# Transposed softmax weights in three parts, one load in the place of two of them, and low weights on VectorE

### Which function is being tuned?

```python
h = h + 0.5 * swiglu(rmsnorm(h, norm_ffn1), gate1, up1, down1)      # D_FF = 2816
u = rmsnorm(h, norm_mix)
(gq, gk, gv, gr, glr, dq, dk, dv, iq, ik, iw, ga, gb) = split_in(u @ w_in)
y_a = gla_mixer(gq, gk, gv, gr, glr, w_lr, b_lr, gla_norm)          # 4 heads
y_b = dsa_mixer(dq, dk, dv, iq, ik, iw, rel_bias)                   # 8 heads, top-k keys
merged = sigmoid(ga) * (y_a @ w_up_a) + sigmoid(gb) * (y_b @ w_up_b)
h = h + merged @ w_out
h = h + 0.5 * swiglu(rmsnorm(h, norm_ffn2), gate2, up2, down2)
return rmsnorm(h, norm_final)[:, 16:]
```

### Which lines change?

`pT` becomes three tiles of 128x4x256, one for each group of readers, and `weighted` reads its part as it lies. The third of the region that the last group reads stays, and the other two become one more late region, `parts`, into which the last load `fd5` goes, free after the second group of `weighted` and issued ahead of `f1g0`. Tiles of the second feed-forward part (`h2s`, `x2T`, `fs`) move out of that region. In the main stage the low weights of chunks 4 to 86 are made by VectorE, each after an evacuation; GpSimd makes chunk 3 and chunks 87 to 96. One semaphore (`eps_ok`) is dropped for another that comes later on the same engine.

```diff
@@ -90,6 +90,7 @@
 G_MISC = len(STREAM)
 STREAM += [("misc",)] + [("gk", _h) for _h in range(GH)]
 G_END = len(STREAM)
+G_POOL = G_MISC - KT + 3
 K_OF = [i for n in PARTS for i in range(n)]
 RAW, SPLIT = 3, 3
 
@@ -109,7 +110,7 @@
 EARLY_EVERY, EARLY_FROM = 2, 8
 
 LATE = {"gla": LOAD["dv0"], "bias": LOAD["dv1"], "rows": LOAD["ub1"], "tokens": LOAD["f1g0"],
-        "values": LOAD["f0g0"]}
+        "values": LOAD["f0g0"], "parts": LOAD["fd5"]}
 
 SLOT, BEFORE = [], []
 for _s in range(len(LOADS)):
@@ -252,12 +253,14 @@
         u = put("u", [P, KT, NT])
         P0 = C0 + 4 * RCOLS
         put = region(P0, Z0)
-        pT = put("pT", [P, len(CHUNKS) - 1, ROWS])
+        pT = [put(f"pT{i}", [P, len(CHUNKS) - 1, PART]) for i in range(3)]
         P1 = put.here()
-        put = region(P0, P1)
+        P2 = P0 + 2 * (P1 - P0) // 3
+        x2T = region(R1 + 4 * FT * OWN, Z1)("x2T", [P, KT, OWN])
+        put = region(R2 + 4 * NL * GH * OWN + 4 * BANK)
         h2s = put("h2s", [P, KT, OWN])
-        x2T = put("x2T", [P, KT, OWN])
-        fs = [put(f"fs{i}", [P, BANK]) for i in range(2)]
+        fs = [put("fs0", [P, BANK]), region(R2 + 4 * BANK)("fs1", [P, BANK])]
+        put = region(P2, P1)
         fa = [put(f"fa{i}", [P, BANK]) for i in range(2)]
         put = region(N0, N1)
         pT0 = put("pT0", [P, ROWS], F32R)
@@ -316,7 +319,7 @@
 
         late = {}
         for n, start, end in (("bias", P1, arena_bytes), ("rows", H0, A0), ("gla", C0, P0), ("tokens", A1, R1),
-                              ("values", Z1, R2)):
+                              ("values", Z1, R2), ("parts", P0, P2)):
             late[n] = region(start, end)(f"late_{n}", [P, min(RCOLS, (end - start) // 4)])
 
         def ring_at(name):
@@ -325,7 +328,7 @@
             return late[s_][:, :] if s_ in late else ring[:, s_, :]
 
         names = """vecs_in consts2 biases w_hi w_lo w_used evac x_hi x_lo squared ss_acc ss_sum rms_ok
-            few_ok spread rstd_ok eps_ok lvl_cast ones_ok anew zh_ok wz_ok mz_ok ukeep_ok um_ok prm_ok ul_ok prm_in pl_ok gnorm_in
+            few_ok spread rstd_ok lvl_cast ones_ok anew zh_ok wz_ok mz_ok ukeep_ok um_ok prm_ok ul_ok prm_in pl_ok gnorm_in
             sig gated gated2 act_hi act_lo line_mm line_ok line_st strip_in uown_g uown_ok u_ok hown_ok iw_mm iw_ok
             z_mm zb_ok iq_ev iqt_mm iqT_ok s_mm s_relu s_acc sum_mm tk tkm mask_ok gq_ev gqt_mm qo_ok softp_ok g_ok
             b_ok bl_ok ek_ok ke_ok bo_ok lvl_d lvl_e lvl_x qe_e qe_ok lv_mm lv_ok az_ok dq_ev dqt_mm dqT_ok wk_mm
@@ -343,7 +346,8 @@
 
 
         late_free = {"bias": (s["lm_ok"], TILES), "gla": (s["lg_first"], 1), "rows": (s["pt_mm"], TILES + 2),
-                     "tokens": (s["zt_mm"], 3 * KT), "values": (s["ring_used"], plain.index("gv1") + 1)}
+                     "tokens": (s["zt_mm"], 3 * KT), "values": (s["ring_used"], plain.index("gv1") + 1),
+                     "parts": (s["zt_mm"], 2 * KT)}
 
         def ring_free(name):
 
@@ -408,7 +412,9 @@
             for t in range(TILES):
                 sp.dma_start(strip[:, t, :], bass.AP(bias_line, t * (AH // TILES) * LINE + OWN - 1,
                                                      [[LINE, AH // TILES], [-1, OWN], [1, NT]])).then_inc(s["strip_in"], 16)
-            for name in LOADS[EARLY:]:
+            for name in LOADS[EARLY:-1]:
+                if LOAD[name] == LATE["tokens"]:
+                    own(LOADS[-1])
                 own(name)
             for c in range(2):
                 sp.wait_ge(s["out_ok"], c + 1)
@@ -427,7 +433,9 @@
             pool.memset(mean[:, :], 1.0 / D).then_inc(s["ones_ok"], 1)
             pool.wait_ge(s["w_lo"], SPLIT)
             pool.wait_ge(s["ss_acc"], KT - 1)
-            for g in range(SPLIT, G_END):
+            lo(SPLIT)
+            pool.wait_ge(s["w_lo"], G_POOL)
+            for g in range(G_POOL, G_END):
                 if g == G_MISC + 2:
                     pool.wait_ge(s["ss_acc"], 2 * KT - 1)
                 lo(g)
@@ -506,7 +514,7 @@
             for m in range(3, KT):
                 first_square(m)
             hi(SPLIT)
-            act.wait_ge(s["eps_ok"], 1)
+            act.wait_ge(s["w_lo"], 1)
             act.activation(rms2[:, :], eps[:, :], ACT.Sqrt)
             act.wait_ge(s["ss_sum"], 1)
             act.activation(rms_few, pb[0:SPAN, 4, 0:SPANS], ACT.Sqrt, bias=eps[0:SPAN, :]).then_inc(s["rms_ok"], 1)
@@ -641,7 +649,8 @@
 
             def weights_T(i, tile, bank, bank0, o):
                 act.wait_ge(s["pt_mm"], i + 1)
-                act.activation(pT[:, :, tile * P:(tile + 1) * P], pb[:, bank, :].rearrange("p (c n) -> p c n", n=P),
+                part, o2 = (1 + tile % 2, tile // 2 * P) if tile < TILES else (0, (tile - TILES) * P)
+                act.activation(pT[part][:, :, o2:o2 + P], pb[:, bank, :].rearrange("p (c n) -> p c n", n=P),
                                ACT.Copy).then_inc(s["pt_ok"], 1)
                 act.activation(pT0[0:3 * STACK, tile * P:(tile + 1) * P], pb[0:3 * STACK, bank0, o:o + P], ACT.Copy)\
                    .then_inc(s["pt_ok"], 1)
@@ -1029,13 +1038,13 @@
             pe.wait_ge(s["ukeep_ok"], 1)
             own_part(GATE_BANKS[2], "gb1", lambda k: ukeep[:, k - KT // 2, :], BANK, 1)
 
-            def weighted(m, bank, rows, out):
+            def weighted(m, bank, part, rows, out):
 
                 pe.matmul(out(pb[:, bank, 0:PART]), utok0[0:3 * STACK, m * P:(m + 1) * P], rows(pT0[0:3 * STACK, :]),
                           start=True, stop=False)
                 for c, (t0, n) in enumerate(CHUNKS):
                     if c:
-                        mm = pe.matmul(out(pb[:, bank, 0:PART]), utok[0:n, c - 1, m * P:(m + 1) * P], rows(pT[0:n, c - 1, :]),
+                        mm = pe.matmul(pb[:, bank, 0:PART], utok[0:n, c - 1, m * P:(m + 1) * P], pT[part][0:n, c - 1, :],
                                        start=False, stop=c == len(CHUNKS) - 1)
                 mm.then_inc(s["zt_mm"], 1)
 
@@ -1054,7 +1063,7 @@
             for m in range(KT):
                 if m >= 2:
                     pe.wait_ge(s["zt_ok"], m - 1)
-                weighted(m, m % 2, lambda x: x[:, AH * OWN:ROWS], lambda x: x)
+                weighted(m, m % 2, 0, lambda x: x[:, AH * OWN:ROWS], lambda x: x)
                 for t in {2: (0, 1), 5: (2, 3)}.get(m, ()):
                     row_T(t)
 
@@ -1102,7 +1111,7 @@
             for half in range(2):
                 for m in range(KT):
                     pe.wait_ge(s["zt_ok"], (half + 1) * KT + m - 1)
-                    weighted(m, m % 2, lambda x: pair_heads(x[:, 0:AH * OWN], half),
+                    weighted(m, m % 2, 1 + half, lambda x: pair_heads(x[:, 0:AH * OWN], half),
                              lambda x: x.rearrange("p (a n) -> p a n", a=2))
                     if (half, m) == (0, 1):
                         pe.wait_ge(s["ya_ok"], 2)
@@ -1250,11 +1259,19 @@
                 dve.wait_ge(s["w_used"], g + 1)
                 dve.tensor_tensor(two(dst), wide(PAIR[g]), two(rstd[:, :]), ALU.mult).then_inc(s["evac"], 1)
 
-            dve.memset(eps[:, :], EPS).then_inc(s["eps_ok"], 1)
+            dve.memset(eps[:, :], EPS)
 
             def lo(g):
+                cols = STREAM[g][3] * P if STREAM[g][0] == "down" else KT * P
                 dve.wait_ge(s["w_hi"], g + 1)
-                dve.tensor_tensor(wl[:, g, :], raw[:, g, :], f(wh[:, g, :]), ALU.subtract).then_inc(s["w_lo"], 1)
+                dve.tensor_tensor(wl[:, g % SPLIT, 0:cols], raw[:, g % RAW, 0:cols], f(wh[:, g % SPLIT, 0:cols]),
+                                  ALU.subtract).then_inc(s["w_lo"], 1)
+
+            def next_lo(g):
+                if g == 1:
+                    dve.wait_ge(s["w_lo"], SPLIT + 1)
+                if 0 < g < G_POOL - SPLIT:
+                    lo(g + SPLIT)
 
             lo(0)
             dve.wait_ge(s["vecs_in"], 16)
@@ -1275,6 +1292,7 @@
                 kind = STREAM[g]
                 if kind[0] == "gate":
                     normed(zg[:, :], g)
+                    next_lo(g)
                     dve.wait_ge(s["sig"], nth + 1)
                     dve.tensor_tensor(g2[:, :], zg[:, :], sg[:, :], ALU.mult).then_inc(s["gated"], 1)
                     dve.wait_ge(s["gated"], nth + 1)
```

### Where does the old version spend its time?

The page is one execution under the profiler, slowest core; times in us unless marked ns, Lnnn a source line. Parts: engine busy times, 40 slices in busy tenths (PEclk is TensorE's granted clock), DMA queues, the critical chain, the costliest instruction groups (busy, mean ns, idle before and its releaser), DMA issues.

```text
span 691.1 us, 11515 instructions; the slowest of 8 cores (685.7 to 691.1 us)
## 1 busy us (share of the span) xinstructions
PE 679.7 (98%) x5091; PEld 583.0 (84%) x5091; DVE 272.8 (39%) x348; ACT 210.3 (30%) x328; POOL 189.0 (27%) x132
## 2 busy tenths in 40 slices
PE   9999999999999999999999999999999999999986
PEld 9999999999999999999999998745676877863344
DVE  3553543354235423543364686195454000020101
ACT  4632322322222222222222562217644321111110
POOL 0144523632454245424542452010080000000000
PEclk9999999999999999999999999999999999999998
DMA  8356736733652134213422342559985889599994
GB/s 236 101 138 156 232 91 165 246 93 108 177 175 62 46 109 129 77 54 101 129 77 52 86 136 77 217 168 314 329 292 184 297 286 328 212 313 320 329 341 158
DMA packets 24505, 123.44 MB, mean 179 GB/s; under 512 B 2864, under 2 KB 5680, under 8 KB 19976
## 3 DMA queue, kind: packets, MB, share of 16 engines
q1 hardware_dynamic: 24008, 122.29, 55.8%
q10 hardware_dynamic: 448, 0.43, 0.3%
HBM read 122.42 MB, written 0.28 MB: 178 GB/s over the span
## 4 chain that ended last, share of the span: by engine, by line
PE 89%; DMA 8%; POOL 1%; ACT 1%; DVE 0%; issue 0%; SPq 0%; DVEq 0%; ACTq 0%
PE pb L759 57%; PE pb L796 8%; PE pb L1038 6%; DMA late_bias<-in_w_own 5%; PE pb L1019 4%; DMA raw<-in_w_up 3%; PE pb L1127 2%; PE pb L1211 2%; PE pb L940 1%; PE pb L1090 1%; PE pb L1069 1%; PE pb L1168 1%; POOL wl L424 1%; PE pb L788 1%; PE pb L967 1%; ACT wh L477 1%
## 5 line engine op out<-in xcount | busy, mean ns | idle before, releaser
L424 POOL TENSOR_TENSOR wl<-raw,wh 128x1024 fp32r<-128x1024 f32 (+2 forms) x94 | 170.8, 1821 | 260.8 <-ACT wh L477 231.0
L759 PE MATMUL pb<-xh,wh 128*128 128x264 f32 x784 | 161.0, 286 | 1.8 <-POOL wl L424 1.6
L759 PE MATMUL pb<-xl,wh 128*128 128x264 f32 x784 | 159.9, 285 | 0.0
L759 PE MATMUL pb<-xh,wl 128*128 128x264 f32 x784 | 159.8, 285 | 0.0
L477 ACT ACTIVATE wh<-raw 128x1024 fp32r<-128x1024 f32 (+2 forms) x97 | 80.6, 831 | 258.7 <-PE pb L759 235.5
L759 PEld LDWEIGHTS pb<-xh,wh 128*128 128x128 f32 x784 | 122.0, 188 | 4.0 <-DVE hT L1300 1.6
L759 PEld LDWEIGHTS pb<-xl,wh 128*128 128x128 f32 x784 | 121.6, 188 | 0.0
L759 PEld LDWEIGHTS pb<-xh,wl 128*128 128x128 f32 x784 | 121.5, 189 | 0.0
L759 PE MATMUL pb<-ah,wh 128*128 128x264 f32 x352 | 71.8, 285 | 0.0
L759 PE MATMUL pb<-ah,wl 128*128 128x264 f32 x352 | 71.6, 285 | 0.0
L759 PE MATMUL pb<-al,wh 128*128 128x264 f32 x352 | 71.6, 285 | 0.0
(11 more groups left out here) (271 smaller groups left out, 616.0 us busy)
## 6 DMA issues: line engine op xcount, KB each, us to landing
ring<-in_w_own SPq DMA_DIRECT2D x19, 2048.0 KB, 12.8
raw<-in_w_up SPq DMA_DIRECT2D x44, 512.0 KB, 4.9
ring<-in_w_own SPq DMA_DIRECT2D x20, 512.0 KB, 5.5
raw<-in_w_down SPq DMA_DIRECT2D x32, 256.0 KB, 2.7
late_gla<-in_w_own SPq DMA_DIRECT2D x3, 2048.0 KB, 8.5
late_bias<-in_w_own SPq DMA_DIRECT2D x3, 2048.0 KB, 12.0
ring<-in_w_own SPq DMA_DIRECT2D x3, 1536.0 KB, 21.2
late_rows<-in_w_own SPq DMA_DIRECT2D x2, 2048.0 KB, 13.3
```

What stands on the lines that cost most here:

```text
L424: pool.tensor_tensor(wl[:, g % SPLIT, 0:cols], raw[:, g % RAW, 0:cols], f(wh[:, g % SPLIT, 0:cols]), ALU.subtract).then_inc(s["w_lo"], 1)
L759: mm = pe.matmul(pb[:, b + i, 0:HALF], w, x[:, k, i * HALF:(i + 1) * HALF], start=k == 0 and n == 0, stop=k == kts - 1 and n == 2)
```

### How long did it take before?

| what | value |
|---|---|
| time, median of 3 runs (lowest to highest) | 692.13 us (690.41 to 693.24) |
| the profiled execution's own time; its span | 692.86 us; 691.1 us |
| TensorE busy | 679.7 us (98%) |
| VectorE, ScalarE, GpSimd busy | 272.8, 210.3, 189.0 us |
| mean granted TensorE clock of the cores | 0.996 to 0.998 |
| mean duration of the products that read `pT` | 379 ns, x192 |
| products with `fd3` (region `bias`): start, length | 675.12 us, 5.36 us |
| products with `fd2` (region `tokens`): start, length | 668.95 us, 3.67 us |
| load `fd5`: issued, from issue to landing | 649.32 us, 33.6 us |
| load `f1g0`: issued | 598.21 us |
| chain of waits from the last gap: products of the down weights | 10.78 us |

### What was expected?

The prediction took TensorE to bound the main stage and most of the kernel, while the tail waits for loads. Its terms: 692.1 - 0.5 (main stage) - 0.3 (tail) = 691.3 us, range 687.6 to 693.8 us.

### Faster or slower?

The kernel needs nearly the same time, 0.29% less.

The kernel after takes 690.05 us (median), the kernel before 692.17 us in the same rounds. The ratio is 0.9971, 95% interval 0.9958 to 0.9984: 2.0 us less (1.1 to 2.9 us), a small gain and inside "within 0.5%". The forecast was 691.3 us.

What follows compares the result with a forecast made beforehand.

Steps and rivals of the forecast that it cites:

- the term for the tail: Tail: fd3 lands as before if the queue serves loads in order; freed bandwidth at most, 0.3 us less.
- The main stage bound by TensorE: Main stage: moving 83 of 94 low-weight subtractions to VectorE ends only TensorE's 1.6 us of waits; gain 0.5 us.
- VectorE gets back much of what it takes over: Main stage: VectorE's 128x528 products, 1.9 us beside GpSimd, should speed up, offsetting much of its added 1.2 us subtractions.
- Contiguous pieces bring nothing to the products: Products reading the transposed weights in three parts: strided and contiguous ones both take 379 ns, so no gain.
- The moved load fits into the gap of the DMA engines: Before the tail: the 1 MB of fd5 goes where the DMA engines were 39% busy; no cost counted.
- The rival, that `fd5` shares its bandwidth with `fd3`: Tail: fd5's 3.2 us leave it, time near 687.5 us; chance 0.26 for faster by over 0.5%.
- The rival on the slower side: Before the tail: fd5 overfills its gap, delays f1g0 by up to 3.2 us; 695 us; chance 0.12 for over 0.5% slower.

### Why the forecast held as a whole and missed in its tail

The main cause of the measured 2.0 us is the order of the loads. With the softmax weights in three tiles and the last load (1 MB of down weights, `fd5`) ahead of its turn alone, the kernel took 1.9 us less (ratio 0.9973, interval 0.9957 to 0.9990). With the same tiles and the load back in its own turn, nothing was left of it: a core's mean span was 688.64 us, 688.49 us before (each uncertain by about 0.27). The low weights on VectorE are the smaller part, 0.7 us less alone (ratio 0.9990, interval 0.9977 to 1.0003), which by itself is not clear of noise. The two parts add up to 2.6 us, which the interval of the whole (1.1 to 2.9 us) holds.

The forecast gain was 0.8 us (691.3 us) and the measured one 2.0 us. That the time came out within 0.5% and in the stated range (687.6 to 693.8 us) owes to the width of the range, not to the term for the tail.

- **The main stage bound by TensorE, 0.5 us from it (0 to 1.6).** Right in its mechanism, and near in size as far as the noise lets one see: 0.7 us alone (interval -0.2 to 1.6), and 1.2 us (interval 0.3 to 2.0) where VectorE made only the first 32 chunks' low weights. The wait was no matter of GpSimd's load over 400 us but of two places, at about 69 and 124 us, where a raw load of 512 KB landed 5.9 and 7.0 us after its place was free and the two subtractions around it took 3.4 us; on VectorE they took 1.72 us at the second. The cores do not all wait there: core 3, the slowest, waited 1.6 us, two of the eight not at all. The start of the tail came 0.74 us earlier on the mean of the cores (658.47 ± 0.21 to 657.73 ± 0.13 us over all traces), and 2 us earlier on the latest one (660.76 of 32 cores, 658.70 of 24).
- **VectorE gets back much of what it takes over.** Right: its product of 128x528 fell from 1884 to 704 ns once GpSimd did no subtraction beside it. The Trainium skill, "SBUF — State Buffer", section "SBUF: two separate sides", says that VectorE and GpSimd share a port pair as an exclusive lock, held for a whole instruction, when VectorE has two operands in SBUF; this trace agrees, with 704 against 1884 ns for such a product, and the product with one operand in PSUM stayed at 708 ns in both kernels. In the kernel in which VectorE made only the early low weights the same product took 705 ns early and 2168 ns later, beside GpSimd.
- **Contiguous pieces bring nothing to the products.** Right: 379 ns in both kernels, and the kernel with the new layout and the old order of loads was no faster.
- **The moved load fits into the gap of the DMA engines.** Right: their share rose from 0.39 on core 3 before to 0.83 on core 1 after, the next load (`f1g0`) was issued 62.0 us ahead of the tail on every core of both kernels, and leaving the moved load out altogether gave no more (1.0 us less than before, 1.4 us with it, each uncertain by about 0.3).
- **The tail gains 0.3 us, as `fd5` stood behind the load that TensorE waited for, and TensorE never waited for `fd5`.** This is the step that failed: the term was mis-sized, 0.3 us for a measured 1.9 us (a core's mean span: 1.4 us). It had two flaws. The one was to read it from one core. TensorE indeed never waited for `fd5`, on any core. But core 3 waited for `fd2` and `fd3` only; five of the eight cores (1, 2, 4, 6, 7) also waited 0.5 to 2.7 us for `fd4`, the load right before `fd5`. The other was "if the queue serves its loads in order, `fd3` lands as before". With 1 MB less behind it `fd3` was there 0.7 us earlier and `fd4` 1.2 us earlier (each uncertain by about 0.3), and the tail ended 1.4 us earlier (25.40 to 24.01 us after the first down product, 30 and 22 traces of cores; 1.1 us without the profile of one kernel's slowest execution). With nearly all 3 MB behind it gone, `fd3` was there 1.2 us earlier (uncertain by 0.5) and the tail ended 4.4 us earlier, in part because `fd4` then had almost nothing to load.
- **The rival, that `fd5` shares its bandwidth with `fd3` and that all 3.2 us of it (1 MB at 328 GB/s) come back (687.5 us).** The runs bear out its direction, and about half of its size: 1.4 to 1.9 us of 3.2. (Its time does not follow from the terms of the forecast: 692.1 - 0.5 - 3.2 gives 688.4 us.) Its reason, that by 675.1 us most of the bytes behind `fd3` had moved too, was a wrong reading, with something right in it. On that core of the kernel before the DMA engines moved 354 GB/s for the 4.9 us after that time and 98 GB/s for 3.0 us more, about 2.0 of the 3.1 million bytes behind `fd3`. So most of them moved afterwards, but some 1.1 million had moved before `fd3` let its products start (0.8 to 1.4 million on the eight cores). Later loads thus do move while an earlier one is not yet there. How that delays the earlier one is argued here, not shown. On one core with hardly a byte behind `fd3`, the mean share of the 16 DMA engines fell to 0.50 and then 0.14 in the last two microseconds before the products with `fd3` started, at 672.36 us. So a load's last bytes come when the engines have little else of it to move. If the engines that are done already work on the next load meanwhile, and all share one limit of bandwidth, taking that next load away helps the last ones by a part of its length. The Trainium skill, "DMA: Bandwidth & Descriptors", section "Two DMAs through the same engine are not ordered", says that nothing orders transfers across the 16 engines. This fits the fall of the share, but no run here took the times of single DMA engines. Nor does a run tell this from another cause, that the cores, which all run their tails at one time and all have 1 MB less to load there, take bandwidth from one another.
- **The rival on the slower side, that the moved load pushes the next one back (695 us).** It did not come: see the moved load above.

What remains in the tail after the change: TensorE still stood there for 3.6 us on the mean of the cores, 1.5 us before `fd3` and 2.1 us before `fd4`; before, it was 3.6 us too, 2.2 us before `fd3`, 1.2 us before `fd4` and 0.2 us before `fd2`. In this one pair of profiles the tail is only 0.4 us shorter (25.19 to 24.81 us), which their noise of about 0.4 us would cover; the larger share of the moved load rests on the times and the pooled traces above. The slow products after a gap stayed too: 32 products took 5.1 to 5.4 us in place of 3.67 on six of the eight cores before, and on five after. The stream of loads is still as long as before in front of these two, and only what lay behind them is shorter.

### What carries over to other kernels?

Where a tail waits for a queue of loads, a load moved from the queue's end into an earlier idle stretch of the DMA engines can help even if it stood behind the load that is waited for; but here by a part of its own length only (1.4 to 1.9 us of 3.2). Read such waits on every core, not on the slowest one of one profile: here the load waited for differed from core to core. A wait that only some cores have can count for more than its mean, if these are the cores that set the time: with the low weights on VectorE the mean span of a core fell by 0.4 us, that of the slowest core by 1.0 us.

### What did the runs show of the hardware?

- A VectorE product of 128x528 with two inputs in SBUF: a mean of 1884 ns with GpSimd making the low weights beside it, 704 ns with GpSimd idle. GpSimd's own subtraction of 128x1024 took about 2.4 us at the critical place, VectorE's 1.24 us.
- The landing of a 2 MB load, read from the start of its products, differed by up to 2.8 us between cores at the same place of the same queue (`fd3` from 12.16 to 14.95 us after the first down product, kernel before).
- After a gap of 2.2 to 3.3 us in the tail, TensorE's next 32 products took 5.1 to 5.4 us on some cores (granted clock 0.66 in that window of the kernel before, between the levels of 1.2 and 2.4 GHz) and 3.67 us on others that had idled as long: core 1 before idled 2.8 us and went on at 3.67 us.
